# A decoder step with expert retrieval: prompt groups' transfers laid out in longer runs, scores stored by token

## The diff under test

- The host lays out the input of each group (`x_group0` to `x_group2`, the first with the sample's columns behind its own) and its cosine and sine tables (`tabs_group0` to `tabs_group2`) so that a partition's share is one contiguous run. One load replaces two for the first group's input, and one replaces two or four for the tables.
- The values' scratch `vv_dram` changes from [token, column] to [partition, tile, column], so that the load of all tiles reads one run a partition.
- The scores' scratch changes from [unit, row, 256] to [tile, token, head, 256]; one store takes two heads of all 128 tokens of a group's tiles, where four stores of 32 partitions each took one head. The buffer in SBUF doubles to two pairs of heads. A unit's load picks 32 tokens of four heads by a strided read. The sample's scores get a scratch of their own in the old layout.

```diff
-("s_dram", [ROUTES, P, 2 * NK]), ... ("vv_dram", [SEQ, H * DN])
+("s_dram", [PT, P, H, 2 * NK]), ("ss_dram", [H // 2, P, 2 * NK]), ... ("vv_dram", [P, PT, H * DN])
...
     def score_rows(self, g, s):
-        return self.buf(9216 + 768 * s, g.tiles, 2, NK)
+        return self.buf(9216 + 1536 * s, g.tiles, 4, NK)
...
         if g.first:
-            sp.dma_start(self.xnT(g)[:, :, 0:g.T], I["xT"][:, :, cols]).then_inc(self.x_in, 16)
-            sp.dma_start(self.xnT(g)[:, :, g.T:], I["xT"][:, :, SEQ:SEQ + NS]).then_inc(self.x_in, 16)
+            sp.dma_start(self.xnT(g), I["x_group0"]).then_inc(self.x_in, 16)
...
-            sp.dma_start(self.xnT(g), I["xT"][:, :, cols]).then_inc(self.x_in, 16)
+            sp.dma_start(self.xnT(g), I[f"x_group{g.i}"]).then_inc(self.x_in, 16)
         for j in range(3):
             self.load_item(sp, g, j)
-        for s, name in enumerate(("cos", "sin")):
-            sp.dma_start(self.tab(g, s)[:, 0:g.T], I[name][:, cols]).then_inc(self.tabs_in, 16)
-            if g.first:
-                sp.dma_start(self.tab(g, s)[:, g.T:], I[name][:, SEQ:SEQ + NS]).then_inc(self.tabs_in, 16)
+        sp.dma_start(self.tabs(g), I[f"tabs_group{g.i}"]).then_inc(self.tabs_in, 16)
...
-            sp.dma_start(self.env["vv_dram"][tile * P:(tile + 1) * P, :], self.v_stage(tile % 2)).then_inc(...)
+            sp.dma_start(self.env["vv_dram"][:, tile, :], self.v_stage(tile % 2)).then_inc(...)
...
-        sp.dma_start(self.vv()[:, 0:tiles, :], self.env["vv_dram"][0:tiles * P, :].rearrange("(t p) c -> p t c", p=P)).then_inc(self.vv_in, 16)
+        sp.dma_start(self.vv()[:, 0:tiles, :], self.env["vv_dram"][:, 0:tiles, :]).then_inc(self.vv_in, 16)
...
-            sp = main.to(g.after(f"s{2 * h + 2}" if h + 1 < H else "s_end"))
-            sp.wait_ge(self.k_out, 16 * g.i + 2 * h + 2)
-            i, m = h % 4, h // 4
-            for j in range(4):
-                dst = by_unit[g.tile0:g.tile0 + g.tiles, 4 * m + j, 32 * i:32 * i + 32, :].rearrange("t p c -> p t c")
-                sp.dma_start(dst, self.score_rows(g, h % 2)[32 * j:32 * j + 32].rearrange("p t s k -> p t (s k)")).then_inc(self.stored[h % 2], 16)
+            if h % 2:
+                sp = main.to(g.after(f"s{2 * h + 2}" if h + 1 < H else "s_end"))
+                sp.wait_ge(self.k_out, 16 * g.i + 2 * h + 2)
+                dst = by_token[:, g.tile0:g.tile0 + g.tiles, h - 1:h + 1, :].rearrange("p t h c -> p t (h c)")
+                sp.dma_start(dst, self.score_rows(g, h // 2 % 2).rearrange("p t s k -> p t (s k)")).then_inc(self.stored[h // 2 % 2], 16)
...
-            if j % 2 == 0 and (g.i or h >= 2):
-                dve.wait_ge(self.stored[h % 2], 256 * g.i + 64 * (h // 2))
+            if j % 4 == 0 and (g.i or h >= 4):
+                dve.wait_ge(self.stored[h // 2 % 2], 32 * g.i + 16 * (h // 4))
...
     def load(self, sp, u):
         need(sp, self.s_used, u)
-        sp.dma_start(self.s.rearrange("p a b -> p (a b)"), self.scores[u]).then_inc(self.s_in, 16)
+        s = self.s.rearrange("p a b -> p (a b)")
+        if u < PT * H:
+            t, m, j = u // 8, u % 8 // 4, u % 4
+            sp.dma_start(s, self.scores[t, 32 * j:32 * j + 32, 4 * m:4 * m + 4, :].rearrange("p i c -> i p c")).then_inc(self.s_in, 16)
+        else:
+            sp.dma_start(s, self.sample_scores[u - PT * H]).then_inc(self.s_in, 16)
```

More of the change, by code:

```diff
@@ L88, in build @@
         env = dict(nc=nc, I=I, O=O, ar=ar, C=C, const=const, ids=ar.at(LATE, P, N_IDS).bitcast(U32), gates=ar.at(LATE + N_IDS, P, N_IDS))
-        for name, shape in (("new_rows", [NS, KL + DR]), ("s_dram", [ROUTES, P, 2 * NK]), ("h_dram", [TOK, D]), ("xn2_dram", [TOK, D]),
+        for name, shape in (("new_rows", [NS, KL + DR]), ("s_dram", [PT, P, H, 2 * NK]), ("ss_dram", [H // 2, P, 2 * NK]), ("h_dram", [TOK, D]), ("xn2_dram", [TOK, D]),
                             ("xns_dram", [P, KD, NS]), ("zls_dram", [P, G, NS]), ("qls_dram", [P, 2, H * NS]), ("qrs_dram", [DR, H * NS]),
-                            ("kn_dram", [H * DN, SEQ]), ("kr_dram", [H * DR, SEQ]), ("vv_dram", [SEQ, H * DN])):
+                            ("kn_dram", [H * DN, SEQ]), ("kr_dram", [H * DR, SEQ]), ("vv_dram", [P, PT, H * DN])):
             env[name] = nc.dram_tensor(name, shape, F32, kind="Internal").ap()
@@ L371, in rr, with tabs @@
         return self.buf(14656 + 384 * s, g.N)
+    def tabs(self, g):
+        return self.buf(15424, 2, g.N)
     def tab(self, g, s):
-        return self.buf(15424 + 384 * s, g.N)
+        return self.tabs(g)[:, s, :]
     def rot(self, g, s):
@@ L449, in x_need @@
     def x_need(self, g):
-        return 16 * (g.i + 2)
+        return 16 * (g.i + 1)
     def tabs_need(self, g):
-        return 32 * (g.i + 2)
+        return 16 * (g.i + 1)
     def outs_need(self, g):
@@ L478, in begin @@
         sp = main.to(0 if g.first else self.groups[g.i - 1].at("s1"))
-        I, cols = self.I, self.cols(g)
+        I = self.I
         if g.first:
-            sp.dma_start(self.xnT(g)[:, :, 0:g.T], I["xT"][:, :, cols]).then_inc(self.x_in, 16)
-            sp.dma_start(self.xnT(g)[:, :, g.T:], I["xT"][:, :, SEQ:SEQ + NS]).then_inc(self.x_in, 16)
+            sp.dma_start(self.xnT(g), I["x_group0"]).then_inc(self.x_in, 16)
             sp.dma_start(self.env["const"][:, 0:CONST_COLS], I["consts"]).then_inc(self.consts_in, 16)
@@ L533, in keep @@
             sp.wait_ge(self.v_out, tile + 1)
-            sp.dma_start(self.env["vv_dram"][tile * P:(tile + 1) * P, :], self.v_stage(tile % 2)).then_inc(self.v_stored[tile % 2], 16)
+            sp.dma_start(self.env["vv_dram"][:, tile, :], self.v_stage(tile % 2)).then_inc(self.v_stored[tile % 2], 16)
         if g.first:
@@ L634, in keep_scores @@
     def keep_scores(self, main, g):
-        by_unit = self.env["s_dram"][0:PT * 8].rearrange("(t u) p c -> t u p c", u=8)
+        by_token = self.env["s_dram"].rearrange("t p h c -> p t h c")
         for h in range(H):
@@ L653, in keep_scores @@
                 for b in range(2):
-                    sp.wait_ge(self.stored[b], 256 * g.i + 128)
+                    sp.wait_ge(self.stored[b], 32 * g.i + 16)
         sp = main.to(g.after("s_end", 1))
         for b in range(2):
-            sp.wait_ge(self.stored[b], 256 * (g.i + 1))
+            sp.wait_ge(self.stored[b], 32 * (g.i + 1))
     def tensor(self, main, g):
@@ L1370, in dve_scores @@
                 dve.wait_ge(self.rows_stored, 32 * (g.tile0 + g.tiles))
-            if j % 2 == 0 and (g.i or h >= 2):
-                dve.wait_ge(self.stored[h % 2], 256 * g.i + 64 * (h // 2))
-            v.tensor_copy(self.score_rows(g, h % 2)[:, :, j % 2, :], ps[:, 4 + j % 2, 0:g.T].rearrange("p (t k) -> p t k", t=g.tiles)).then_inc(self.k_out, 1)
+            if j % 4 == 0 and (g.i or h >= 4):
+                dve.wait_ge(self.stored[h // 2 % 2], 32 * g.i + 16 * (h // 4))
+            v.tensor_copy(self.score_rows(g, h // 2 % 2)[:, :, j % 4, :], ps[:, 4 + j % 2, 0:g.T].rearrange("p (t k) -> p t k", t=g.tiles)).then_inc(self.k_out, 1)
 def by_batch(ap, h):
@@ L1402, in __init__ @@
         assert w <= TOP
-        self.scores = env["s_dram"]
+        self.scores, self.sample_scores = env["s_dram"], env["ss_dram"]
         self.s_in, self.s_used, self.b_done, self.e_done, self.done = (sem("h_" + n) for n in ("s_in", "s_used", "best", "exp", "done"))
@@ L1827, in clear @@
         for b in range(2):
-            pool.wait_ge(prompt.stored[b], 256 * len(GROUPS_OF))
+            pool.wait_ge(prompt.stored[b], 32 * len(GROUPS_OF))
         g.memset(self.new_page, 0.0)
@@ L2142, in __init__ @@
         self.stored, self.rows_stored = pr.stored, pr.rows_stored
-        self.m0, self.w0, self.s0, self.stored0, self.rows0 = KD * n, 64 * n, 16 * n, 256 * n, 32 * PT
+        self.m0, self.w0, self.s0, self.stored0, self.rows0 = KD * n, 64 * n, 16 * n, 32 * n, 32 * PT
     def last_store(self):
@@ L2183, in sync @@
             for j in range(2):
-                sp.dma_start(env["s_dram"][PT * 8 + 2 * m + j, 32 * i:32 * i + 32, :], self.out[32 * j:32 * j + 32, h % 2, :]).then_inc(self.stored[h % 2], 16)
+                sp.dma_start(env["ss_dram"][2 * m + j, 32 * i:32 * i + 32, :], self.out[32 * j:32 * j + 32, h % 2, :]).then_inc(self.stored[h % 2], 16)
         sp.wait_ge(self.rows_stored, self.rows0 + 32)
@@ L2364 @@
     arrays = {
-        "consts": consts, "xT": chunked(x.T), "x_tok": x, "cos": cos, "sin": sin, "spread": spread.astype(np.float32),
+        "consts": consts, "x_tok": x, "spread": spread.astype(np.float32),
         "w_front": np.stack([chunked(front[:, j * P:(j + 1) * P]).reshape(P, D) for j in range(11)]),
@@ L2374 @@
     }
+    first = 0
+    for i, tiles in enumerate(GROUPS_OF):
+        tokens = np.r_[first:first + tiles * P, SEQ:SEQ + (0 if i else NS)]
+        arrays[f"x_group{i}"], arrays[f"tabs_group{i}"] = chunked(x[tokens].T), np.stack([cos[:, tokens], sin[:, tokens]], axis=1)
+        first += tiles * P
```

## The computation

```python
def mixer_projections(xn, pos, p):
    proj = jnp.einsum('btd,de->bte', xn, p['w_in'])
    ...
    kr = rope(k_rope[:, :, None, :], pos)[:, :, 0, :]
    return q, c, kr, u_pool, gates

def prompt_attention(q, c, kr, p):
    k = mla_keys(c, kr, p)
    v = jnp.einsum('btc,chd->bthd', c, p['w_uv'])
    ...                                   # causal softmax over the prompt, per head

def peer(xn, p):                          # 8 heads, 2 halves, 128 keys, top 16
    q = jnp.einsum('nd,de->ne', xt, p['peer_w_q']).reshape(n_tok, PEER_HEADS, 2, PEER_HALF)
    s = jnp.einsum('nhpd,hpkd->nhpk', q, p['peer_keys']).astype(jnp.float32)
    s_top, i_top = lax.top_k(s, PEER_TOPK)
    ...                                   # best 16 of the 16x16 sums, softmax gate
        u = p['peer_u'][ek]
        v = p['peer_v'][ek]
        a = jax.nn.gelu(jnp.einsum('td,ted->te', xk, u))
        return jnp.einsum('te,ted->td', gk * a, v)

def merge_and_channel_mix(x, attn, pool, gates, p):
    ...
    h = x + jnp.einsum('btd,de->bte', mixed, p['w_out'])
    return h + peer(rmsnorm(h, p['norm2_w']), p)
```

## Where the time went without the edit

| | us |
|---|---|
| median of 3 runs | 4198.56 |
| lowest and highest | 4188.65 to 4207.18 |
| the profiled execution | 4220.85 |
| its span in the trace | 4219.0 |
| TensorE matmul busy | 3136.2 (74%) |
| VectorE busy | 2688.4 (64%) |
| GpSimd busy | 2430.7 (58%) |
| ScalarE busy | 954.4 (23%) |

### Profiler output for the unedited kernel

One profiled execution on the slowest core, in us unless ns is written; L12 is line 12 of the kernel. 1 busy time (PEld: TensorE's weight loads), 2 busy tenths in 40 slices (PEclk: granted clock), 3 DMA queues, 4 the chain that ended last, 5 costly groups with the idle time before them and its releaser, 6 DMA issues.

```text
span 4219.0 us, 44745 instructions
## 1 busy us (share of the span) xinstructions
PE 3136.2 (74%) x13299; PEld 1628.6 (39%) x13299; DVE 2688.4 (64%) x6876; ACT 954.4 (23%) x1891; POOL 2430.7 (58%) x2196
## 2 busy tenths in 40 slices
PE   8896867987786888885778887788878857563345
PEld 5665424533342544342434444344434424230001
DVE  2313976665677766654777877788778765556543
ACT  1200122111122310200344334433343311100000
POOL 0000555665774566666566766666656666667776
PEclk9698978998996889897888999899989877665567
DMA  4445887999998899999889988899888899999998
GB/s 120 99 154 178 304 316 279 411 395 389 378 407 309 279 366 410 392 406 365 297 319 333 336 314 331 306 337 348 328 317 324 324 351 415 355 410 371 370 374 335
DMA packets 432834, 1387.34 MB, mean 329 GB/s; under 512 B 60553, under 2 KB 118890, under 8 KB 428306
## 3 DMA queue, kind: packets, MB, share of 16 engines
q0 software_dynamic: 313344, 1140.99, 71.6%
q1 hardware_dynamic: 119250, 243.49, 16.6%
HBM read 1354.17 MB, written 30.11 MB: 328 GB/s over the span
## 4 chain that ended last, share of the span: by engine, by line
PE 41%; POOL 15%; DMA 12%; issue 12%; DVE 11%; another core or an unknown queue 3%; ACT 3%; DVEq 2%; SPq 1%; ACTq 0%; POOLq 0%
POOL arena L1550 15%; PE ps L1863 10%; DMA arena<-in_peer_v,arena 7%; PE ps L1613 7%; PE ps L705 3%; DVE arena L1658 3%; PE ps L915 3%; PE ps L972 3%; DMA arena<-in_w_peer 2%; PE ps L937 2%; PE ps L1871 2%; PE ps L1849 2%; PE ps L1894 2%; PE ps L872 1%
## 5 line engine op out<-in xcount | busy, mean ns | idle before, releaser
L1550 POOL DMA_INDIRECT arena<-in_peer_v,arena x1088 | 1214.0, 1116 | 992.5 <-PE ps L1613 668.4
L1658 DVE CUSTOM_DVE_ANT_0 arena<-arena 128x1024 f32<-128x1024 f32 x1088 | 1321.7, 1222 | 557.6 <-DMA arena<-in_peer_u,arena 483.5
L1550 POOL DMA_INDIRECT arena<-in_peer_u,arena x1088 | 1215.2, 1117 | 770.4 <-DVEq L1488 400.1
L1613 PE MATMUL ps<-arena 128*32 128x512 f32 x4352 | 700.2, 730 | 462.0 <-DMA arena<-in_peer_v,arena 421.3
L1863 PE MATMUL ps<-arena 128*128 128x512 f32 x1056 | 584.8, 681 | 41.8 <-ACT arena L1955 23.4
L1613 PEld LDWEIGHTS ps<-arena 128*32 128x32 f32 x4352 | 145.8, 124 | 863.1 <-issue 849.4
L2015 DVE TENSOR_REDUCE arena<-arena 128x8 f32<-128x512 f32 x264 | 180.8, 685 | 205.2 <-ACT arena L1955 154.4
L972 PE MATMUL ps<-arena 128*128 128x384 f32 (+1 forms) x768 | 254.8, 486 | 57.9 <-DMA arena<-in_w_peer 50.7
L1863 PEld LDWEIGHTS ps<-arena 128*128 128x128 f32 x1056 | 205.3, 216 | 232.9 <-issue 222.9
L1955 ACT ACTIVATE arena<-ps 128x512 f32<-128x512 f32 x264 | 158.0, 599 | 399.4 <-PE ps L1863 316.9
L915 PE MATMUL ps<-arena 128*128 128x384 f32 (+1 forms) x768 | 233.2, 458 | 4.2 <-ACT arena L1129 2.1
(11 more groups left out here) (232 smaller groups left out, 3783.5 us busy)
## 6 DMA issues: line engine op xcount, KB each, us to landing
arena<-in_w_merge SPq DMA_DIRECT2D x32, 1536.0 KB
arena<-in_w_peer SPq DMA_DIRECT2D x64, 576.0 KB
arena<-in_cache SPq DMA_DIRECT2D x256, 144.0 KB
arena<-in_peer_u,arena POOLq DMA_INDIRECT x1088
arena<-in_peer_v,arena POOLq DMA_INDIRECT x1088
arena<-in_w_front SPq DMA_DIRECT2D x33, 512.0 KB
arena<-in_w_out SPq DMA_DIRECT2D x24, 512.0 KB
arena<-s_dram SPq DMA_DIRECT2D x68, 128.0 KB
```

Of the source, the lines that this page charges most:

```text
L1550: self.nc.gpsimd.indirect_dma_start(out=ring[:, slot, :], out_offset=None, in_=self.I[table], in_offset=bass.IndirectOffsetOnAxis(ap=self. ...
L1613: mm = self.nc.tensor.matmul(self.acc[32 * j:32 * j + 32, n, :], self.diag[:, (q0 + j) // 16 % DIAGS, (q0 + j) % 16, :], self.v_ring[:, (q ...
L1658: self.nc.vector.tensor_tensor_reduce(out=u, in0=u, in1=self.xrep[jg % self.XBUF], scale=1.0, scalar=0.0, op0=ALU.mult, op1=ALU.add, accum ...
```

## Timing with the edit

Slower: a run takes 1.2% more time than it did.

The changed kernel took 4249.45 us (median of 10 runs, 4228.20 to 4263.05) against 4198.41 us for the kernel before (10 runs, 4179.08 to 4223.99). The ratio is 1.0115, with a 95% interval of 1.0086 to 1.0144: about 51 us slower by the medians. (The ratios of this document are taken from all the runs and not from the two medians, so the two differ by up to 0.2%.) The profiled execution took 4243.85 us, its span is 4242.0 us. The profiled execution of before was a long one for its kernel (span 4219.0 us), so these two traces differ by only 23 us of the 51.

What follows compares the result with a forecast made beforehand. Waits count in full before the gathers; from 440 to 1990 us DMA engines, 94 to 96% busy, bound it. Head 9 us, fewer packets 7 and shorter queues 2 make 18 off 4198.56: 4180 us, between 4152 and 4210.

Steps and rivals of the forecast that it cites:

- the loads of the ranking keep 1 KB pieces: Score loads for the ranking on VectorE: pieces stay 1 KB and bytes stay, with no time put on them.
- The rival named for slower: Runs of 10 to 16 KB hold the engines in front of gathers, ending at 4222 us; slower by over 0.5%: chance 0.11.
- six loads at 7 us each: The slower case's cost: six loads of long runs ahead of gathers, 7 us each, giving 4222 us after the head's gain.
- The head: First 440 us, before the gathers, where each wait counts in full: 9 us off together.
- the first input load: First 440 us: this 6.29 us load becomes one of long runs, 2 us off.
- the queued peer weight load: First 440 us: 12.32 us load behind the next group's input, weights and tables; a shorter queue takes 4 us off.
- fewer issues and stores by token: First 440 us: saves perhaps 3 us, no more, because ranking on VectorE paces the last score loads.
- The packet count: Contiguous runs of score stores, input, values' loads and tables: about 10,000 fewer, 6,500 of them in the later two groups.
- the price of a packet: Overlapped stretch: about 17 ns a packet free of bytes; 6,500 packets over 16 engines give 7 us.

## Looking back

### Why the prediction was wrong

The prediction was 18 us faster, 4180 us, with a range up to 4210, and the kernel took 4249.45 us against 4198.41, 51 us slower. The direction was wrong.

**The step that failed: "the loads of the ranking keep 1 KB pieces".** A unit's score load brings 128 KB of scores to the ranking on VectorE, once for every 16 slots of gathers. The prediction counted its pieces and bytes, found both unchanged, and put no time on it. The pieces are unchanged, but the load's outer dimension went from 128 rows to 4 heads. That is the main cause of the outcome: with only that altered in the kernel before, by one unused row in the scratch after every 32, the kernel took 4234.89 us against 4189.32 us, a ratio of 1.0110, where the whole change has 1.0115. With the load alone split into four transfers of 32 rows, the changed kernel took 4196.60 us against the same 4189.32, a ratio of 1.0028. The load ran on 4 DMA engines instead of 16, as far as can be counted: it ends in 4 packets of 4 bytes instead of 16, and with an unused row after 64 rows, an outer dimension of 2, the excess grew from 46 to 129 us. The trace doesn't number the engines.

**How it costs time** is shown in part. The load slows the gathers beside it, and it comes later itself: VectorE idles 55.7 us before the ranking's first line where it idled 26.8 (28.8 us of the 55.7 stand under "issue" in the profile, but end just after the load's last packets). The gathers' packets took 3050.0 us as a mean of 16 engines, for the same rows that took 3021.5. Averaged over 53 loads, in the first and the second 3 us after a load's first packet 377 and 365 GB/s moved before, 341 and 316 after. That is 255 KB less for each load, or 0.7 us at 365 GB/s; over the 59 prompt units that are loaded beside gathers, an estimate of 41 us of the 51, uncertain by some 14 us as the loads scatter. How the 51 us divide between slower gathers and VectorE's 29 us of longer waits stays open, because the two overlap. That time is lost without longer waits is shown by the kernel before with its score load split into four transfers of 32 rows: the gathers' packets took 3039.3 us there and VectorE's waits 28.8, and its ratio is 1.0061 (1.0023 to 1.0099). The prediction had said itself that from 440 to 1990 us the DMA engines are 94 to 96% busy; it then looked only for what the change takes off them, and not for the transfers that recur with every unit to the end of the kernel.

**The rival named for slower**, that runs of 10 to 16 KB hold the engines in front of gathers, is not it. With the long runs of input, tables and values kept, and the scores as before, the ratio was 0.9979 (0.9956 to 1.0001), with no more episodes of slow gather packets than before. Its sum is off too: six loads at 7 us each, with the head's 9 us of gain, give 4232 us; 4222 takes off the whole 18.

**The head.** The prediction took 9 us off the first 440 us. The experts program starts 1.4 us earlier in the profiled execution of the changed kernel, and 5.9 us earlier without the scores' part (424.1 against 430.0 us). Of the terms, the first input load is 0.9 us shorter and lands 1.65 us earlier (at 6.15 us against 7.80) where 2 were put on it, and the wait for the queued peer weight load is 1.2 us shorter, without the scores' part not shorter at all (12.28 against 12.32 us), where 4 were. On fewer issues and stores by token 3 us were put; here the chain of the changed kernel lost. Before:

```profile
369.82 4.07 DMA arena<-s_dram
```

The changed kernel:

```profile
365.25 4.81 DMA arena<-s_dram
```

It reached the first score load 4.6 us earlier than before, and had 1.4 us of that left at the first dot product; the second score load is the one that grew from 8.41 to 10.01 us. These are single executions.

**The packet count** was right, and the price of a packet was near. About 10,000 fewer data packets were counted; the queue's 12,192 fewer packets less the 2,208 of 4 bytes that end transfers are 9,984. An estimate of 17 ns a packet free of bytes was used; two packets of 1 KB took 107 ns and one of 2 KB 91.3 ns in the trace of before, a difference of 16. The packet time of the queue of ordinary transfers fell by 4.4 us an engine (700.9 to 696.5) in the changed kernel, where 10,000 times 17 ns over 16 engines is 11, and by 7.7 us (to 693.2) for 5,888 fewer data packets with the scores left as before. What this gave the kernel's time isn't shown. That the gain without the scores' part isn't clear of zero agrees with a term of a few us.

**The scores' stores.** What storing by token is worth by itself stays open. The split of the load by rows costs 26 us on the kernel before by its ratio of 1.0061 (between 10 and 42 by the interval; 34 by the medians, 4223.13 against 4189.39 us), and the changed kernel with that split has a ratio of 1.0028. The rest of the change may then be worth 0.33%, some 14 us; the two intervals overlap, so this is argued and not shown.

### What to carry to other kernels

A new layout in DRAM changes the form of every later read of it. Beside run length and bytes, look at the outermost dimension that each transfer ends up with: a contiguous block of 128 rows, or a dimension of 128 partitions, kept all 16 DMA engines at work here, by the count of closing packets, and a dimension of four heads left twelve out. When a load seems not to be waited for, look also at the idle time under "issue" at the line that needs it. Where the DMA engines bound the kernel, cost the small transfer that recurs in every unit first. One unused row in a scratch is enough to make, or to test, such a difference, and counting the 4-byte packets that end a transfer shows it in a trace, with no further run.

### What the runs showed of the hardware that was not expected

- More gather packets were slow than four engines can carry. If gather packets are spread evenly, four engines hold a quarter of them; up to 77% took 174 ns or more in a microsecond during the changed kernel's loads, with a median of 185 ns against 159. So it isn't only the gather packets of the four engines that slow down; why is open.
- Sixteen engines are not enough to avoid it. Four transfers of 32 rows each, contiguous in DRAM and on 16 engines, made up to 62% slow; four transfers of 256 B columns over all 128 rows left 6%, and one transfer of 128 rows of 1 KB, at over 60 packets in its first microsecond, 5%. In these forms the gathers stayed fast where a row of the load takes the same place among 128 as in a gather. The Trainium skill, page "DMA: Bandwidth & Descriptors", section "The descriptor swizzle", says that in a 128-partition transfer each engine writes a fixed set of eight partitions. The runs agree with a cost for transfers that break such a pairing; that the engines then meet at the same partitions' port is inferred and wasn't isolated.
- The two splits have as many 4-byte packets that end transfers, 16,681 each, and their times' intervals overlap (1.0023 to 1.0099 by rows, 1.0002 to 1.0057 by columns), so the times alone don't settle the slow packets' share. The packets' time, as a mean of 16 engines, tells them apart: by rows the gathers took 17.8 us more than before and the ordinary queue 6.3, by columns the gathers 4.6 and the ordinary queue, with its smaller pieces, 19.4.
